# FFN input weights: where in the last own step, and on the way back, their eight pieces are loaded

## The edit

The SBUF layout of the projection weights is reordered (Wk goes from the front to the end of them, Wo ahead of Wq), so that Wfi0 and the first `wfi1_cols` columns of Wfi1 lie over Wv, Wqa and Wkava alone: 21,120 bytes less 11,264, or 4928 of 5632 columns. These are loaded after convolution ("q", 15, 1), in the second quarter of the last own step. The rest of Wfi1, Wfi2 and Wfi3 are loaded after ("q", 15, 3). On the way back, blocks 3, 5, 7 and 9 load Wfi4 to Wfi7 as before, and blocks 0 and 1 load nothing.

```diff
-    Wk = M.tile("Wk", [128, 8, 512], BF16)
     Wv = M.tile("Wv", [128, 8, WV], BF16)
 
     own_mark = M.top
     Wqa = M.tile("Wqa", [128, 8, 512], BF16)
     Wkava = M.tile("Wkava", [128, 8, 256], BF16)
+    wfi1_cols = (M.top - w_mark - 4 * DFF) // 2
+    Wo = M.tile("Wo", [128, 8, 512], BF16)
     Wq = M.tile("Wq", [128, 8, 512], BF16)
-    Wo = M.tile("Wo", [128, 8, 512], BF16)
     own_end = M.top
+    Wk = M.tile("Wk", [128, 8, 512], BF16)
+    w_end = M.top
...
-    M.top = own_end
+    M.top = w_end
...
-            pe.wait_ge(s_wfi, 16 * 8)
+            pe.wait_ge(s_wfi, 16 * 9)
...
+                if key == ("q", 15, 1):
+                    act.wait_ge(s_mm["v"], 64)
+                    act.wait_ge(s_mm["qa"], 8)
+                    act.wait_ge(s_mm["kava"], 4)
+                    act.wait_ge(d_wfi, 16 * 24)
+                    load_wfi(0)
+                    act.dma_start(out=Wfi[1][:, 0:wfi1_cols], in_=wfi_s[1, :, 0:wfi1_cols]).then_inc(s_wfi, 16)
                 if key == ("q", 15, 3):
                     finish(79)
-                    act.wait_ge(d_wfi, 16 * 24)
-                    load_wfi(0)
-                    load_wfi(1)
+                    act.wait_ge(s_mm["q"], 16)
+                    act.wait_ge(s_mm["o"], 8)
+                    act.dma_start(out=Wfi[1][:, wfi1_cols:], in_=wfi_s[1, :, wfi1_cols:]).then_inc(s_wfi, 16)
+                    load_wfi(2)
+                    load_wfi(3)
...
-                if k in (0, 1, 3, 5, 7, 9):
-                    load_wfi(2 + (0, 1, 3, 5, 7, 9).index(k))
+                if k in (3, 5, 7, 9):
+                    load_wfi(4 + (3, 5, 7, 9).index(k))
```

## The computation

```python
proj = hmix @ w_in
q_a, k_a, v_a, q_m, k_m, v_m, o_m, gates = jnp.split(proj, IN_SPLITS, axis=-1)
att = rms_norm(banded_attention(q_a, k_a, v_a, sink), g_attn_out)
h_fwd = mlstm_chunkwise(qm, km, vm, i_f, f_f)
h_bwd = flip(mlstm_chunkwise(flip(qm), flip(km), flip(vm), flip(i_b), flip(f_b)))
h_m = rms_norm(h_fwd + h_bwd, g_mlstm_out)
h_m = jax.nn.sigmoid(o_m) * h_m
mix = jnp.concatenate([att, h_m], axis=-1) @ w_out
x = x + gate1 * mix
hff = rms_norm(x, g_norm2) * (1.0 + scale2) + shift2
gte, up = jnp.split(hff @ w_ffn_in, 2, axis=-1)
ff = (jax.nn.silu(gte) * up) @ w_ffn_out
return rms_norm(x + gate2 * ff, g_final)
```

## Baseline

| what | value |
|---|---|
| time, median of 3 runs | 1320.09 us (lowest 1319.08) |
| the profiled execution's own time | 1313.28 us |
| its span, slowest core | 1311.7 us |
| busy: PE, VectorE, ScalarE, GpSimd | 83%, 49%, 44%, 33% |
| Wfi<-wfi_s, 8 loads of 1408.0 KB: issue to landing, median | 9.1 us |
| first and last issue of a Wfi load | 646.2 and 750.3 us |
| cf_s<-cfl, 3 stores of 129.0 KB between 620 and 860 us: median to landing | 4.1 us |
| first FFN matmul | 832.8 us |

### Profiler output for the unedited kernel

The page is one execution under the profiler, slowest core; times in us unless marked ns, Lnnn a source line. Parts: engine busy times, 40 slices in busy tenths (PEclk is TensorE's granted clock), DMA queues, the critical chain, the costliest instruction groups (busy, mean ns, idle before and its releaser), DMA issues.

```text
span 1311.7 us, 26796 instructions; the slowest of 8 cores (1304.3 to 1311.7 us)
## 1 busy us (share of the span) xinstructions
PE 1092.8 (83%) x9376; PEld 810.0 (62%) x9376; DVE 638.2 (49%) x1241; ACT 573.1 (44%) x1147; POOL 427.3 (33%) x434
## 2 busy tenths in 40 slices
PE   0259978898988688787648788899999999999996
PEld 0147867787665455454445555677686867768683
DVE  3437777987563445446647766332232322222231
ACT  2267666767555465555545656312131312212120
POOL 1525766776533101100134444113031212313102
PEclk9989989999999899899869999999999999999999
DMA  9864885452599767623687885501010100101000
GB/s 290 228 241 146 221 228 179 161 176 67 116 139 153 119 154 119 140 63 128 171 290 217 278 287 162 206 4 65 1 65 1 65 33 33 65 1 65 1 34 32
DMA packets 47266, 168.78 MB, mean 129 GB/s; under 512 B 5280, under 2 KB 13088, under 8 KB 44192
## 3 DMA queue, kind: packets, MB, share of 16 engines
q1 hardware_dynamic: 40656, 126.81, 28.8%
q0 software_dynamic: 4752, 24.53, 13.4%
q10 hardware_dynamic: 1728, 15.73, 3.8%
HBM read 162.06 MB, written 46.82 MB: 159 GB/s over the span
## 4 chain that ended last, share of the span: by engine, by line
PE 58%; DMA 14%; issue 8%; DVE 8%; ACT 7%; POOL 3%; SPq 1%; ACTq 0%; DVEq 0%; POOLq 0%
PE psum L930 23%; PE psum L952 12%; PE psum L626 5%; DMA x<-xp 4%; DMA x_s<-xb 3%; PE psum L880 2%; PE psum L714 2%; PE psum L606 2%; PE psum L701 2%; DVE cv L1378 2%; PE psum L609 2%; POOL xs L1787 2%; DMA m_t<-m 2%; DMA qT_s<-qT_own 2%; ACT xs L976 1%
## 5 line engine op out<-in xcount | busy, mean ns | idle before, releaser
L930 PE MATMUL psum<-hfT,Wfi 128*128 128x256 bf16 x2816 | 311.2, 273 | 3.1 <-DVE hfT L1691 3.1
L930 PEld LDWEIGHTS psum<-hfT,Wfi 128*128 128x128 bf16 x2816 | 274.9, 98 | 36.8 <-issue 3.8
L1727 DVE TENSOR_TENSOR gu<-psum,sg 128x256 bf16<-128x256 f32 x176 | 73.9, 424 | 208.1 <-ACT sg L1290 206.6
L1290 ACT ACTIVATE sg<-psum 128x256 f32<-128x256 f32 x176 | 66.4, 382 | 238.5 <-PE psum L930 237.8
L1787 POOL TENSOR_SCALAR xs<-x,st 128x1024 f16<-128x1024 f32 x55 | 158.4, 2880 | 9.8 <-POOL st L1781 9.8
L952 PE MATMUL psum<-Wfo,gu 128*128 128x512 bf16 x704 | 153.3, 379 | 0.0
L626 PE MATMUL psum<-hT,Wk 128*128 128x258 bf16 x1024 | 128.3, 280 | 9.3 <-DVE cv L1381 6.9
L952 PEld LDWEIGHTS psum<-Wfo,gu 128*128 128x128 bf16 x704 | 68.9, 98 | 81.3
L626 PEld LDWEIGHTS psum<-hT,Wk 128*128 128x128 bf16 x1024 | 99.8, 100 | 25.1 <-issue 10.1
L1938 POOL TENSOR_TENSOR xb<-tt,xb 128x1024 f32<-128x1024 f32 x12 | 28.2, 2350 | 226.5 <-DVE tt L1750 226.5
L592 PE MATMUL psum<-ident_h,xs 128*128 128x128 f16 x512 | 42.7, 232 | 70.1 <-POOL xs L1787 50.5
(11 more groups left out here) (245 smaller groups left out, 1827.1 us busy)
## 6 DMA issues: line engine op xcount, KB each, us to landing
x<-xp SPq DMA_DIRECT2D x67, 512.0 KB, 4.9
wm<-w_mod SPq DMA_DIRECT2D x32, 512.0 KB, 4.4
wfi_s<-w_fi POOLq DMA_DIRECT2D x16, 704.0 KB, 16.5
Wfi<-wfi_s ACTq DMA_DIRECT2D x8, 1408.0 KB, 9.1
xb<-xp SPq DMA_DIRECT2D x16, 512.0 KB, 5.9
out<-oo SPq DMA_DIRECT2D x16, 512.0 KB, 2.9
x_s<-xb SPq DMA_DIRECT2D x13, 512.0 KB, 5.8
Wfo<-wfo_s SPq DMA_DIRECT2D x2, 2816.0 KB, 18.8
```

The lines of the kernel that those rows point to most:

```text
L930: ins = pe.matmul(banks[m % 4][:, half * 256:(half + 1) * 256], lhsT=Wfi[kc][:, c0:c0 + 128], rhs=hfT_ring[gi % 2][:, kc, :], start=(kc == ...
L1290: act.activation(out=sg_ring[m % 3], in_=banks[m % 4][:, 0:256], func=AF.Silu).then_inc(s_sg, 1)
L1727: dve.tensor_tensor(out=gu[f], in0=banks[m % 4][:, 256:512], in1=sg_ring[m % 3], op=ALU.mult).then_inc(s_gu, 1)
```

## Measured

New time over old: 0.9942, so faster.

The changed kernel takes 1309.67 us (median of 7 runs, 1306.98 at the lowest) against 1320.2 us for the kernel before. The ratio is 0.9942, 95% interval 0.992 to 0.9964: a gain of 7.7 us, between 4.7 and 10.6. Ratios and intervals compare fast runs alone, while the medians of times, here 10.5 us apart, take in slow runs too, in which one die or both ran at a lower clock. The profiled execution of the change took 1314.55 us, its span 1313.0 us on core 7. So the two traces are not compared by their spans, but stage by stage.

The account below looks back on a forecast made before the run. From about 600 to 690 us, where the last own step hands over to the way back, it took transfers, not TensorE, to end the waits. Terms -5.5, -2, about -1 and +1 give -7.5 from 1320: 1312 us, range 1305 to 1320.

Parts of the forecast that it names:

- The state store: Before the barrier at the last own step's end: the 129 KB store (cf_s) falls from 11.59 to some 6 us, -5.5.
- The attention store: The store that the barrier at the step's end waits for: from 6.13 to about 4 us, -2.
- Loads behind the barrier: At the start of the way back: without the rest of a piece, these loads give about 1 us.
- The w_out loads: In the last own step, at 616 us: the load of 5.38 us may wait 1 us for the early pieces.

## Review

### Why the prediction had the time, and which of its terms it mis-sized

It forecast 1312 us and a gain of 7.5 us; measured were 1309.67 us and a gain of 7.7 us (4.7 to 10.6). The main cause is the one that it named. In the last 30 us ahead of the barrier between the last own step and the way back, the DMA engines were busy with four weight pieces (share 0.82 from 656 to 668 us on the profiled core), and two small stores on the way to the barrier, one of a state and one of attention, shared the engines with them. The change takes 1.875 of these pieces (2.7 MB) to a stretch where the engines stood almost idle (share 0.00 from 600 to 607 us, 0.20 from 607 to 616). From its issue to its landing the state store fell from 11.8 to 6.6 us, the attention store from 6.6 to 1.8 us (medians of eight cores).

Point by point:

- **The state store, forecast -5.5 us.** Measured -5.0, from its issue to the cast that needs it (12.2 to 7.2 us).
- **The attention store, forecast 6 to 4 us, -2.** The stretch from that cast to the barrier became 2.1 us shorter (8.0 to 5.9), but not for the reason given. The store fell by 4.8 us and no longer ends the wait: on all eight cores the chain into the barrier now goes through VectorE's last scalings of Wout. 2.7 of the 4.8 us were lost to them; that the size agreed is luck.
- **Loads behind the barrier, forecast -1 us.** From the barrier to the first addition of the residual 15.8 became 14.9 us. The whole way back did not get shorter (156.3 us before, 157.0 after; taken core by core, the medians are 155.4 and 157.4). Its tenth block came 12.8 us after the ninth instead of 10.3, but that is no effect of the moved pieces: with the new SBUF layout and the old load times it was 12.7.
- **The w_out loads, forecast +1 us.** This is the term that was mis-sized. Counted from ScalarE's exponential of the gates in the second quarter of the last own step, the step's last tanh came 3.8 us later, and the state store was issued 3.2 us later. The prediction priced the transfer alone, at half of what it came to (5.38 us became 7.58 on the profiled core; medians 5.1 and 6.8): it had the early pieces landed some 9 us after their issue, and they took 10 to 14. It did not price what stood behind the load: on the profiled core VectorE waited 3.94 us in front of the scaling, TensorE then idled 5.38 us and came back below full clock. When the w_out loads were issued ahead of the early weights, VectorE's wait was gone on all cores. The four cores whose clock had not already fallen ahead of the early loads then had the last tanh at 26.8 us, where such cores had 29.9 to 31.2 with the change and 26.6 to 27.6 before. How the early pieces slow the w_out load is shown only in part: it took over 6 us on five cores (one before), but on three of the five the early pieces had landed when it was issued.

In the traces this makes +3.2 - 5.0 - 2.1 = -3.9 us at the barrier and, with +0.7 on the way back, -3.2 us at the first FFN matmul, where the prediction had all of its 7.5 us. The lower end of the timed gain is 4.7 us, so some of it stays unexplained. There is one trace of each kernel, and that of the kernel before is of an execution faster than all its timed runs here. The trace with the new layout and the old load times has its first FFN matmul at 227.5 us, as the kernel before, but from the gates' exponential to the last instruction the medians are 706.4 us before, 709.0 with the layout alone and 704.7 with the change. Against that second trace the gain is 4.3 us; the rest stays open. As the loss in the step was three to four times its term, and the attention store's gain was cut short by VectorE, the closeness of the total is in large part luck.

That the times of the loads did it, and not their new places in SBUF, was shown by leaving parts out. The new SBUF layout with the old load times took 1317.13 us against 1317.45 before (ratio 0.9986, not clear of 1). Four pieces at the step's end, with none early, made the state store slower still (14.4 us to its landing) and gained nothing clear (ratio 0.998). The early loads alone, with pieces 2 and 3 back on the way back's first two blocks, gave 0.9965.

Taking pieces away from the barrier is not enough; it matters where they go. One other place was tried. When two pieces were moved from the barrier to the end of the way back instead, the barrier opened at 66.0 us, earlier than with the change (67.2). But 4.0 of the 5.1 us gained at the barrier were paid back, mostly in the tenth block of the way back, where a 256 KB load that met the moved piece took 14.63 us (8.34 before), and the ratio was 0.9976.

The prediction put 5.5 us of the wait for the state store on the piece issued 1.6 us behind it, and left some 6 us to the two pieces ahead; the runs bear this out. With two pieces ahead and one behind, the store landed 11.8 us after its issue; with two ahead and none behind (the two pieces moved to the end of the way back) after 6.4 us. With only 0.18 MB ahead, a piece 1.5 to 2.2 us behind cost nothing: the store landed after 2.2 us. On how such traffic is shared, the Trainium skill, "DMA: Bandwidth & Descriptors", section "Queues, rings and completion order", says that each DMA engine takes packets in turn from the queues that have work for it. These figures agree that loads from ScalarE's queue slow a store from SyncE's, though the queues differ; the taking in turn itself no run here shows.

### What to carry to other kernels

Look in the windows view for stretches with no DMA traffic ahead of a barrier, and move bulk loads there from the stretch where the barrier's own small stores are in flight; moved behind the barrier, they met the next small load here and lost 4.0 of 5.1 us. Before filling a hole, ask which small load comes next and which in-order engine stands behind it: here VectorE's wait of 3.94 us delayed all that was queued there and left TensorE idle and then at a lower clock. Ask also what ends the wait once the stores are fast: here VectorE's last scalings of Wout took over. Compare stages from a common instruction on all cores, and like cores with like, since six of seven executions of the changed kernel lay between 1306.98 and 1314.55 us and cores entered the stage at different clocks.

### What the runs showed of the hardware

- A store of 129 KB landed 2.2 to 14.4 us after its issue (medians of eight cores), by what 1408 KB loads from another engine's queue stood around it: 2.2 with 0.18 MB ahead and one piece 1.5 to 2.2 us behind, 6.4 with two pieces ahead and none behind, 6.6 with 2.125 ahead, 11.8 with two ahead and one 1.0 to 1.9 us behind, 14.4 with four ahead. With the new layout alone and the loads as before it was 11.3, but 6.0 on two of the eight cores; why is not shown.
- A wait of some 3 us on VectorE went with a lower TensorE clock behind it. On cores where VectorE waited 2.71 to 4.13 us for w_out in the change, the clock granted from 22 to 27 us was 0.66 to 0.79, against 1.00 on seven of eight cores before. With four pieces at the step's end and nothing early, one core waited 2.79 us; its clock there was 0.78 and its last tanh at 29.9 us, where the seven others had 26.6 to 28.0.
- The clock also fell without that wait. In the first 11 us after the gates' exponential it was 0.93 to 0.95 on 8 of 40 core records of the five kernels with no early loads in flight then, and on 10 of 24 of the three with them. On all these 18 it had been at 0.50 until less than 1 us ahead of the gates' exponential, and no core issued its early loads sooner than 0.7 us behind that, so its own early loads did not start it. Without early loads such cores had the step's last tanh at 29.6 to 29.8 us, where most others had 26.6 to 26.9. What starts it stays open.
- Issuing the early loads a quarter later, or w_out ahead of them, brought the first FFN matmul to 221.5 and 220.8 us, from 224.2 with the change, in the traces, and the times (ratios 0.9957 and 0.9959) did not follow. What takes these some 3 us back stays open.
